# Hybrid decoder layer: the output rows accumulated in memory over a copy of x, with scores, row scalings and squares in new places

### What is the reference?

```python
def reference(x, mem, g_pre, w_in, ...):
    h = rmsnorm(x, g_pre[i])
    proj = h @ w_in[i]
    val, gate = proj[..., :MIX_W], proj[..., MIX_W:]
    u_pool = val[..., :POOL_W]                  # 384
    u_ssm = val[..., POOL_W:POOL_W + SSM_W]     # 384
    q = val[..., POOL_W + SSM_W:]               # 256
    y_pool = pool_mixer(u_pool, w_pool[i], pool_scale[i])
    y_ssm = s5_mixer(u_ssm, ...)
    y_att = memory_attention(q, mem, g_mem[i], w_kv[i])
    y = jnp.concatenate([y_pool, y_ssm, y_att], axis=-1) * jax.nn.silu(gate)
    out = y @ w_out[i]
    x = x + rmsnorm(out, g_post[i])
    return x
```

### Which lines change?

For all tiles but the last, ScalarE's queue issues four DMAs of 1 MB each that copy the tile's x to the output in HBM; the normalised block is then added to the output in HBM by GpSimd's DMA, and SyncE issues no store. SyncE's queue keeps the loads of x and the transposes. Besides, the scores of a unit go ahead of the output half that was before them, the first three squares of the next tile stand between the pool copies, two later ones stand inside the score loop behind the first exponential, and in the gate phase the decay rows and one square stand behind the second gate; two row scalings of VectorE and two powers of GpSimd move by a place or two. The last tile's own output is formed as before.

```diff
--- before.py
+++ after.py
@@ -325,8 +325,9 @@
         o_n = sig("out_normed", [(n, k) for n in tn for k in range(8)])
         x_last = [sig(f"x_last{j}_ld", range(1), 16) for j in range(8)]
         o_x = sig("out_added", range(8))
-        x_add = [sig(f"x_added{k}", [(n, j) for n in range(N - 1) for j in (k, k + 4)], 16) for k in range(4)]
-        out_st = [sig(f"out{k}_st", [(n, j) for n in tn for j in (k, k + 4)], 16) for k in range(4)]
+        x_out = sig("x_to_out", [(n, q) for n in range(N - 1) for q in range(4)], 16)
+        out_st = [sig(f"out{k}_st", [(n, j) for n in range(N - 1) for j in (k, k + 4)], 16) for k in range(4)]
+        last_st = [sig(f"last{k}_st", [(N - 1, j) for j in (k, k + 4)], 16) for k in range(4)]
 
         def rows(d, n, j):
             b, i = tiles[n]
@@ -368,11 +369,8 @@
 
             def store(n, j):
                 k = j % 4
-                if n + 1 < N:
-                    e.wait_ge(x_add[k].sem, x_add[k].at(n, j))
-                else:
-                    e.wait_ge(o_x.sem, o_x.at(j))
-                e.dma_start(out=rows(out_d, n, j), in_=ons[n % 2][k].v()).then_inc(out_st[k].sem, 16)
+                e.wait_ge(o_x.sem, o_x.at(j))
+                e.dma_start(out=rows(out_d, n, j), in_=ons[n % 2][k].v()).then_inc(last_st[k].sem, 16)
 
             def turn_x(front):
                 q = fpos[front]
@@ -447,28 +445,12 @@
                 advance(of_tile(n)[7])
                 for f in of_tile(n)[8:]:
                     advance(f)
-                for f in F[:1]:
+                for f in F[:2]:
                     advance(f)
-                store(n - 1, 0)
-                for f in F[1:2]:
-                    advance(f)
-                store(n - 1, 1)
-                for f in F[2:3]:
-                    load_next(f)
-                for j in range(2, 6):
-                    store(n - 1, j)
-                for f in F[2:3]:
-                    turn_x(f)
-                for f in F[3:4]:
+                for f in F[2:4]:
                     load_next(f)
                     turn_x(f)
-                store(n - 1, 6)
-                for f in F[4:5]:
-                    advance(f)
-                store(n - 1, 7)
-                for f in F[5:6]:
-                    advance(f)
-                for f in F[6:7]:
+                for f in F[4:7]:
                     advance(f)
             e.wait_ge(gmm.sem, gmm.at(N - 1, 7))
             for j in range(8):
@@ -476,7 +458,8 @@
             for j in range(8):
                 store(N - 1, j)
             for j in range(4, 8):
-                e.wait_ge(out_st[j % 4].sem, out_st[j % 4].at(N - 1, j))
+                e.wait_ge(out_st[j % 4].sem, out_st[j % 4].at(N - 2, j))
+                e.wait_ge(last_st[j % 4].sem, last_st[j % 4].at(N - 1, j))
 
         def scalar_program(e):
             def gate_cast(p):
@@ -508,6 +491,12 @@
                 e.activation(out=hTs[0].v([[1, 1024]], off=j * 1024), in_=tr[j % 2].v(),
                              func=AF.Copy).then_inc(hT_cp.sem, 1)
 
+            def x_to_out(n, q):
+                b, i = tiles[n]
+                part = [d[b, i * T + 256 * q:i * T + 256 * q + 256, :].rearrange("(p r) d -> p (r d)", r=2)
+                        for d in (out_d, x_d)]
+                e.dma_start(out=part[0], in_=part[1]).then_inc(x_out.sem, 16)
+
             def glu_tanh(n, u):
                 e.wait_ge(glu_mm.sem, glu_mm.at(n, u))
                 if u > 1:
@@ -623,17 +612,17 @@
                 here = ((0, 1), (2, 2), (3, 3), (5, 4), (6, 5)) if n == 0 else ((2, 6), (5, 7))
                 if n == 0:
                     square(F[0])
-                decay_rows(n, 2)
                 y_gelu(n, 0)
                 lag_copy(n, 0)
                 y_gelu(n, 1)
-                if n > 0 and F:
-                    square(F[5])
                 for k in range(8):
                     gate_silu(n, k)
                     if k == 1:
+                        decay_rows(n, 2)
+                        if n > 0 and F:
+                            square(F[5])
                         lag_copy(n, 1)
-                    if k == 1:
+                    if k == 2:
                         yg_copy(n, 0)
                         yg_copy(n, 1)
                     if k == 5:
@@ -774,19 +763,25 @@
                     if j < len(now):
                         square(now[j])
                 decay_rows(n, 0)
+                x_to_out(n - 1, 0)
                 q_copy(n, 0)
                 ug_copy(n, 0)
                 ug_copy(n, 1)
+                x_to_out(n - 1, 1)
                 q_copy(n, 1)
                 ug_copy(n, 2)
-                for f in F[:3]:
-                    square(f)
+                x_to_out(n - 1, 2)
+                x_to_out(n - 1, 3)
                 for k in range(3):
+                    for f in F[k:k + 1]:
+                        square(f)
                     pool_copy(n, k)
                 if tiles[n][1] == 0:
                     kT_copy(tiles[n][0])
                 for u in U:
                     score_exp(n, u, 0)
+                    if F and u in (2, 3):
+                        square(F[u + 1])
                     out_square(n - 1, 2 * u)
                     out_rstd(n - 1, 2 * u)
                     score_exp(n, u, 1)
@@ -795,8 +790,6 @@
                     out_square(n - 1, 2 * u + 1)
                     out_rstd(n - 1, 2 * u + 1)
                     den_inverse(n, u)
-                    if F and u in (1, 2):
-                        square(F[u + 2])
                 gate_phase(n)
             for u in range(6):
                 glu_tanh(N - 1, u)
@@ -955,7 +948,8 @@
                 o = 4 * (j % 2)
                 k = j % 4
                 if j >= 4:
-                    e.wait_ge(out_st[k].sem, out_st[k].at(n, j - 4))
+                    st = out_st[k] if n + 1 < N else last_st[k]
+                    e.wait_ge(st.sem, st.at(n, j - 4))
                 elif j < 3:
                     e.wait_ge(gmm.sem, gmm.at(n, 7))
                 elif n > 0:
@@ -1202,15 +1196,15 @@
                         h_scale(f)
 
                 window_sum(n, 0)
-                next_scale()
                 att_gate(n, 0)
                 carry_in(n, 2)
                 rotate_in(n, 2, 0)
                 rotate_in(n, 2, 1)
+                next_scale()
                 scans(n, 2)
                 rotate_out(n, 2, 0)
+                rotate_out(n, 2, 1)
                 next_scale()
-                rotate_out(n, 2, 1)
                 att_gate(n, 1)
                 pool_gate(n, 0)
                 if n == 0:
@@ -1296,7 +1290,9 @@
             def residual(n, j):
                 k = j % 4
                 e.wait_ge(o_n.sem, o_n.at(n, j))
-                e.dma_start(out=ons[n % 2][k].v(), in_=rows(x_d, n, j), accum_op=ALU.add).then_inc(x_add[k].sem, 16)
+                if j == 0:
+                    e.wait_ge(x_out.sem, x_out.at(n, 3))
+                e.dma_start(out=rows(out_d, n, j), in_=ons[n % 2][k].v(), accum_op=ALU.add).then_inc(out_st[k].sem, 16)
 
             def halo_move(n):
                 e.wait_ge(pdiff.sem, pdiff.at(n, 2))
@@ -1355,8 +1351,8 @@
                     front_rstd(f)
                 for j in range(8):
                     residual(n - 1, j)
-                    if F and j in (2, 4):
-                        front_rstd(F[3 if j == 2 else 4])
+                    if F and j in (3, 5):
+                        front_rstd(F[3 if j == 3 else 4])
                 for f in F[5:8]:
                     front_rstd(f)
             for u in range(6):
@@ -1802,15 +1798,17 @@
                 if n == 1:
                     e.wait_ge(wo_ld.sem, wo_ld.at(7))
                     e.wait_ge(wo_scaled.sem, wo_scaled.at(2))
+                scores(n, 0, 0)
                 for u in U:
                     out_half(n - 1, 2 * u, 0)
-                    scores(n, u, 0)
                     out_half(n - 1, 2 * u, 1)
                     if u == 1:
                         state_in(n, 1)
                     scores(n, u, 1)
                     out_half(n - 1, 2 * u + 1, 0)
                     out_half(n - 1, 2 * u + 1, 1)
+                    if u < 3:
+                        scores(n, u + 1, 0)
                     values(n, u)
                 gate_phase(n)
 
```

### What did one profiled run look like?

One profiled execution on the slowest core, in us unless ns is written; L12 is line 12 of the kernel. 1 busy time (PEld: TensorE's weight loads), 2 busy tenths in 40 slices (PEclk: granted clock), 3 DMA queues, 4 the chain that ended last, 5 costly groups with the idle time before them and its releaser, 6 DMA issues.

```text
span 1022.8 us, 16981 instructions; the slowest of 8 cores (1001.0 to 1022.8 us)
## 1 busy us (share of the span) xinstructions
PE 920.8 (90%) x5642; PEld 456.4 (45%) x5688; DVE 669.0 (65%) x791; ACT 644.4 (63%) x932; POOL 190.1 (19%) x227
## 2 busy tenths in 40 slices
PE   1888879999999998999998988999999979999976
PEld 1575334534454344534454344534454334534433
DVE  4873558766864757666864757766864748656837
ACT  6566596468745785468745775468745775367624
POOL 1401512212031211212031211212031201111020
PEclk9988889999999999999999999999999999999989
DMA  8914617169623994069623994059623993039134
GB/s 252 240 57 146 106 31 164 54 141 256 142 52 85 234 212 96 2 139 257 142 53 81 224 206 117 1 128 265 149 48 83 235 150 98 1 82 206 48 160 165
DMA packets 102421, 135.75 MB, mean 133 GB/s; under 512 B 69632, under 2 KB 74432, under 8 KB 102336
## 3 DMA queue, kind: packets, MB, share of 16 engines
q1 hardware_dynamic: 91392, 101.50, 36.7%
q0 software_dynamic: 10800, 33.10, 19.5%
q10 hardware_dynamic: 144, 0.07, 0.0%
HBM read 88.57 MB, written 33.55 MB: 119 GB/s over the span
## 4 chain that ended last, share of the span: by engine, by line
PE 58%; DMA 13%; ACT 12%; issue 8%; DVE 7%; POOL 1%; SPq 1%; ACTq 0%; DVEq 0%; POOLq 0%
PE ps_all L1416 23%; PE ps_all L1598 15%; PE ps_all L1394 6%; PE ps_all L1409 5%; DMA late<-hb 4%; DMA late<-x 3%; ACT PY L540 2%; DMA xn<-x 2%; DMA wkv<-w_kv 2%; ACT junk L558 2%; DMA out<-late 2%; PE ps_all L1519 2%; ACT ld L603 1%; PE ps_all L1541 1%; ACT L540 1%
## 5 line engine op out<-in xcount | busy, mean ns | idle before, releaser
L1598 PE MATMUL ps_all<-late,Gt 128*128 128x512 bf16 x994 | 234.5, 383 | 9.5 <-DVE Gt L988 6.8
L1416 PE MATMUL ps_all<-slot_a,wi 128*128 128x512 bf16 x832 | 195.1, 390 | 17.6 <-ACT PY L615 11.2
L1416 PE MATMUL ps_all<-late,wi 128*128 128x512 bf16 x832 | 185.0, 380 | 3.9 <-ACT PY L615 3.8
L1598 PEld LDWEIGHTS ps_all<-late,Gt 128*128 128x128 bf16 x1024 | 94.2, 98 | 132.7 <-issue 31.1
L1416 PEld LDWEIGHTS ps_all<-slot_a,wi 128*128 128x128 bf16 x832 | 80.3, 100 | 117.0 <-issue 32.2
L1416 PEld LDWEIGHTS ps_all<-late,wi 128*128 128x128 bf16 x832 | 79.4, 98 | 97.2 <-issue 4.2
L1286 POOL TENSOR_TENSOR st_in<-st_in,small 128x1 f32<-128x1 f32 x72 | 61.6, 855 | 320.2 <-ACT junk L503 320.1
L558 ACT ACTIVATE junk<-ps_all 128x1024 bf16<-128x1024 f32 x64 | 65.4, 1022 | 55.6 <-PE ps_all L1598 53.0
L964 DVE SCALAR_TENSOR_TENSOR late<-ps_all,st_out,gpost 128x1024 f32<-128x1024 f32 x40 | 51.2, 1281 | 50.7 <-ACT st_out L567 41.1
L503 ACT ACTIVATE junk<-xn 128x1025 bf16<-128x1025 f32 x67 | 70.8, 1057 | 20.9 <-DMA xn<-x 18.1
L1293 POOL TENSOR_TENSOR Gt<-late,Gt 128x512 bf16<-128x512 f32 x48 | 55.3, 1155 | 133.7 <-DVE late L873 133.7
(11 more groups left out here) (152 smaller groups left out, 1328.2 us busy)
## 6 DMA issues: line engine op xcount, KB each, us to landing
xn<-x SPq DMA_DIRECT2D x59, 512.0 KB, 5.5
out<-late SPq DMA_DIRECT2D x40, 512.0 KB, 5.9
late<-x POOLq DMA_DIRECT2D x32, 512.0 KB, 8.2
slot_a<-x POOLq DMA_DIRECT2D x24, 512.0 KB, 6.9
out<-slot_a SPq DMA_DIRECT2D x24, 512.0 KB, 6.0
Gt<-w_in SPq DMA_DIRECT2D x9, 512.0 KB, 16.7
xn<-mem SPq DMA_DIRECT2D x8, 512.0 KB, 4.4
wi<-x SPq DMA_DIRECT2D x8, 512.0 KB, 6.5
```

Source lines behind the costliest of these rows:

```text
L1416: ins = e.matmul(bank.v([[1, 512]], off=512 * h), lhsT=wi.v([[1, 128]], off=dc * 2048 + col), rhs=hTs[n % 2].v([[1024, 4], [1, 128]], off= ...
L1598: ins = e.matmul(out_bank(n, j).v([[1, 512]], off=512 * h), lhsT=Gt.v([[1, 128]], off=c * 1024 + j * 128), rhs=wo.v([[1, 512]], off=c * 10 ...
```

### What were the times without the change?

| What | Value |
|---|---|
| time, median of 3 runs (lowest, highest) | 1048.17 us (1043.15, 1050.69) |
| the profiled execution, its own time | 1024.36 us |
| span of its slowest core (core 6) | 1022.8 us |
| spans of the cores | 1001.0 to 1022.8 us |
| granted TensorE clock, by core | 0.973 to 0.982 |
| busy: PE, DVE, ACT, POOL | 90%, 65%, 63%, 19% |
| DMA queues: SyncE's (q1), GpSimd's (q0), share of 16 engines | 36.7%, 19.5% |
| HBM read, written | 88.57 MB, 33.55 MB |
| steady tiles, 340 to 817 us: PE busy of each 119 or 120 us | 111.9 to 113.3 us |

### What was expected?

TensorE was taken to bound the kernel; 20 us back from its four named waits, less about 6 us taken by other small waits, left a gain of 14 us, to 1034 us, with a range of 1021 to 1052 us.

### What happened to the run time?

Slower: a run takes 1.5% more time than it did.

The changed kernel is slower: 1.0148 times the time of the kernel before, 95% interval 1.0096 to 1.0200. The medians of all executions, 1041.64 us against 1045.1 us before, do not show it, because 15 of 20 executions of the kernel before (those behind the 1048.17 us among them) and four of the changed kernel ran in a slower state of the chip; the ratio is of the others, whose means are 1040.6 us against 1025.4 us before. The profiled execution's slowest core spans 1033.0 us (before: 1022.8), with a granted clock of 0.957 (before: 0.975).

What follows compares the result with a forecast made beforehand.

Steps and rivals of the forecast that it cites:

- TensorE bounds the kernel, and 7 us a tile are left.: Steady tiles of 119 to 120 us: TensorE is busy 112 to 113, so at most about 7 us each can be won.
- The new order gives 20 us, of which other small waits take back 6.: TensorE's waits: 7 us from exponentials, 5 gates, 3 pool copies, 5 state rows; about 6 of the 20 lost again.
- TensorE's four named waits: Gates L615 15.1 us, exponentials L540 10.4, state rows L943 6.7, pool copies L594 5.0; the change touches all four.
- The state wait goes because the store goes.: TensorE's wait for state rows, L943: without the store SyncE no longer stands in front of transposes; 5 of 6.7 us.
- The copy is issued when the traffic is near zero, from 407 to 440 us.: DMA traffic: the copy falls in about 30 us of near-zero traffic, while the busiest stretch loses the store.
- loads of x that share the engines with the copy: DMA engines: the next tile's loads of x share them with the copy, a point against the change; no size given.
- The copy adds no bytes to the DMA engines beyond the store it replaces.: DMA engines: the copy only replaces the store's bytes there, though it adds more to HBM; no size given.
- The strongest way to a slower kernel is a slow addition in memory.: Output addition into HBM far above 9.53 us: 4 us in 7 tiles, about 1062 us; over 1% slower, chance 0.13.

### Why was the prediction wrong?

The forecast was a gain of 14 us, to 1034 us, about 1.4%; the kernel became 1.48% slower (interval 0.96% to 2.00%). The main cause of the loss is that the copies of x from memory to memory are in flight just when the memory rows of the next batch row are turned: the transposes took 19.2 us to land in place of 3.9, and TensorE waited 41.6 us for them in three waits on the slowest core. Moving those copies some 20 us earlier, in the three tiles concerned, left 6.4 us of wait and brought the kernel to 0.9727 of the time before; nothing else was changed.

- **"TensorE bounds the kernel, and 7 us a tile are left."** Right. With no collision TensorE was busy for 118.3 of 119 us of a tile, against 112 to 113 before.
- **"The new order gives 20 us, of which other small waits take back 6."** The direction was right, and so was the idea that other waits would grow; the gain was taken too small. The new order alone, with x added on chip and stored as before, measured 0.9714 of the time before, that is 2.9%. The slowest cores' spans, 1022.8 and 993.6 us, lie 29.2 us apart, against the 14 us forecast. TensorE's four named waits (for gates, exponentials, state rows and pool copies), 37.2 us together before, shrank to 4.8 (gates 4.4, exponentials 0.4, the other two gone), so they gave back 32.4 us and not 20. The other small waits between 130 and 970 us grew from 10.8 to 19.1 us, by 8.3 and not 6 (left out is one wait of 6.8 us that both kernels have, before behind 970 us); 5.6 us of the 19.1 are new waits of the first scores for the copied keys. That makes 24.1 us. TensorE's busy time was 5.4 us shorter as well, 915.4 against 920.8, which nothing here explains.
- **"The state wait goes because the store goes."** It went, but the store was not what had to go. The wait of 6.7 us was read from a chain of addition 9.53 us, store 4.89, transpose 12.17. With all stores kept and only the order changed it disappeared. With the order kept and only the memory path built, so without the stores, it disappeared too, though there TensorE's waits of 66.3 us elsewhere may have covered it. So the store's going was not needed for it; whether it would be enough by itself stays open.
- **"The copy is issued when the traffic is near zero, from 407 to 440 us."** This is the step that failed. The quiet stretch was real in the tile it was read from, but that tile turns no memory rows. In three of the seven tiles the two memory transposes are issued at that same point of the schedule (534 and 536 us in the trace before), with TensorE waiting soon behind them. The prediction never set their time beside that of the copy. It named loads of x that share the engines with the copy, and gave them no price.
- **"The copy adds no bytes to the DMA engines beyond the store it replaces."** True in sum, and beside the point: the store moved in the output stage, the copy moves 4 MB in some 24 us ahead of a transfer on the path. With half the bytes in each copy, at the same places, the transposes landed in 8.2 us in place of 19.2, 6.2 us of wait were left, and the kernel measured 0.9756 of the time before. (That kernel adds x to only half of the rows of all tiles but the last.)
- **"The strongest way to a slower kernel is a slow addition in memory."** The wrong rival. Additions in memory landed in 6.8 and 6.3 us (medians for the two areas that the output blocks lie in), those on chip had taken 8.2 and 6.9.

The parts fit the whole. The new order alone measured 0.9714 of the time before, the memory path alone, in the old order, 1.0434; their product is 1.0136, within the interval of both together, 1.0148. The collision is not the same in the two, though. In the old order it is even dearer, 66.3 us of TensorE's wait in three waits, since there a pool copy stood behind squares that waited for a load of x held up on SyncE's queue.

With the copies moved out of the way the kernel with both parts (0.9727, interval 0.9675 to 0.9780) is no better than the new order without the memory path (0.9714, interval 0.9672 to 0.9756): the whole gain on record is that of the order. Since 6.4 us of the collision's wait were left in it, a gain of the path of that size is not ruled out.

What stays open is how the copy holds the transposes back inside the DMA engines. It is not the size of its packets: with pieces of 4 KB in place of 64 KB packets the kernel measured 1.0117 and TensorE waited 46.0 us. It goes with the bytes in flight. In one stretch of 5 us of the trace with 4 KB pieces the two queues finished as many packets, 113 of the copies against 112 of the transposes' queue, the copy's about eight times as large; in another, 541 to 546 us, the copies finished 149 and the other queue none, and in the 5 us after that 135 against 935. No run told whether that is the sharing of the engines or the making of the descriptors, the single orders that the engines work off.

### What carries over to other kernels?

Before moving traffic into an idle stretch, look at that stretch in every kind of tile, and list the small transfers whose consumer is the bounding engine: a mean share or one window of one tile says nothing of the batch edge. Here a copy in place of a store of equal bytes cost nothing measurable once nothing urgent stood beside it (0.9727 against 0.9714), and a copy that depends on nothing can be issued earlier, here by some 20 us. When a change carries two ideas, build each alone: here one was worth 2.9% and the other cost 4.3%.

### What did the runs show of the hardware that I had not expected?

- DMA transposes of the memory rows, issued in pairs, that land in 3.9 us without the copies took 19.2 us (median of six, up to 23.3) beside 4 MB of copies from memory to memory, and one transpose's issue held SyncE for 14.66 us where it takes 1.23, with the loads of x in the queue behind it.
- An addition whose destination is in memory landed no later (6.8 and 6.3 us) than one whose destination is on chip (8.2 and 6.9 us), each in its own kernel, with its own traffic beside it.
- TensorE's granted clock fell from 1.00 to 0.50 (2.4 to 1.2 GHz) during the wait of 12.56 us, and the first group of products after it took 3.36 us (15 products) in place of 1.91 (16).
